# Decoder trunk: a channel norm's mean and variance moved behind and into the third branch's products, the second convolution cut to single blocks

### Which function is being tuned?

```python
def token_mixing(x, buf_a, buf_b, h0, mem_k, mem_v, ...):
    z = x @ w_in + b_in
    z_a, z_b, z_g, q, z_m = jnp.split(z, SPLITS, axis=-1)
    u = z_a[..., :D_A] * jax.nn.sigmoid(z_a[..., D_A:])
    u_full = jnp.concatenate([buf_a, u], axis=1)
    c_a = causal_depthwise_conv(u_full, w_conv_a, b_conv_a)          # width 31, 512 channels
    y_a = jax.nn.silu(layer_norm(c_a, ln_a_g, ln_a_b)) @ w_a_out
    xb_full = jnp.concatenate([buf_b, z_b], axis=1)
    c_b = causal_depthwise_conv(xb_full, w_conv_b, b_conv_b)         # width 4, 1024 channels
    h_seq, h_last = rg_lru(c_b, h0, w_rg_a, b_rg_a, w_rg_x, b_rg_x, lru_lambda)
    y_b = (h_seq * jax.nn.gelu(z_g)) @ w_b_out
    qh = q.reshape(bsz, t, H_C, DH_C)
    s = jnp.einsum('bthd,bmhd->bhtm', qh, mem_k) * (DH_C ** -0.5)
    p = jax.nn.softmax(s, axis=-1)
    o = jnp.einsum('bhtm,bmhd->bthd', p, mem_v).reshape(bsz, t, D_C)
    y_c = o @ w_c_out
    g = jax.nn.sigmoid(z_m).reshape(bsz, t, N_BRANCH, D_MODEL)
    merged = g[:, :, 0] * y_a + g[:, :, 1] * y_b + g[:, :, 2] * y_c
    return (merged @ w_mix_out, ...)
...
def run_layer(l, x, ...):
    x = layer_norm(ALPHA * x + mix, ln1_g[l], ln1_b[l])
    f = swiglu(...) if l % 2 == 0 else moe_swiglu(...)
    x = layer_norm(ALPHA * x + f, ln2_g[l], ln2_b[l])
```

### What was edited?

In the order of gate blocks and sums (`ATTEND`) the mean comes last, behind all eight gate blocks, and the variance leaves it: TensorE makes it after block 3 of `yc`. Splits may be made six ring units ahead instead of four. VectorE skips a tap at four of the blocks that pass (`zb` 4 and 5, `zg` 0 and 5); of the six taps left it does one before the gate blocks and the rest at gate blocks 0 to 2. The second convolution goes by single blocks, six at gate blocks 2 to 7 and two during `yc`. The mean's subtraction and the squares come after the low halves of the attention's output; blocks 0 to 3 of the gated `yc` come before the norm's reciprocal, blocks 4 to 7 after its product with the sigmoid. ScalarE makes its splits for `yc` before it waits for the variance. In the dense sub-layer VectorE gets one increment of an otherwise unused semaphore in each turn of the loop but the first.

```diff
@@ -71,10 +71,11 @@
 TURN = (2, 0, 1)
 
 ATTEND = [("ob", 0), ("g", 2, 0), ("g", 2, 1), ("ot", 0), ("g", 2, 2), ("g", 2, 3), ("ob", 1), ("g", 2, 4),
-          ("mean", 0), ("g", 2, 5), ("ot", 1), ("g", 2, 6), ("g", 2, 7), ("var", 0)]
-MEAN_AFTER = 4
+          ("g", 2, 5), ("ot", 1), ("g", 2, 6), ("g", 2, 7), ("mean", 0)]
+VAR_AFTER = 3
 TAIL, HEAD = T, T + NSAMP
 LAST = 3
+TAPS_FIRST = 1
 SCORES = [0, 1, 2, 3, 8, 4, 5, 6, 7, 9]
 BRANCHES = [(2, "yc"), (0, "ya"), (1, "yb")]
 SEG_A = K_A - 1 + DSEQ
@@ -271,6 +272,8 @@
                 elif n % 2 == 0:
                     p.step([(l, y, n)])
                     p.step([(l, y, n + 1)], (l, y, n // 2), split=True)
+                    if y == "yc" and n == VAR_AFTER - 1:
+                        p.step([(l, "var", 0)])
             if br == 2:
                 for n in range(2 * JB):
                     p.step([(l, "rg", n)], (l, "rg", n // JB) if n % JB == JB - 1 else None)
@@ -596,7 +599,7 @@
         def near(u, step):
 
             return (plan.split[u] < sum(done <= step for done in split_steps) + AHEAD and
-                    u < sum(done <= step for done in plan.unit_done) + 2 * AHEAD)
+                    u < sum(done <= step for done in plan.unit_done) + SLOTS)
 
         def four_samples(v, q):
 
@@ -1022,10 +1025,10 @@
                     elif key[0] == "g":
                         gates_of(2, key[2], None)
 
+                split_for(tile_of(l, "yc", 1).done)
                 made(l, "var", 0)
                 frees(act.activation(dev, bank(l, "var", 0)[:, 0:T], ACT.Sqrt, scale=1.0 / D_A,
                                      bias=eps_c[:, 0:1]), l, "var", 0)
-                split_for(tile_of(l, "yc", 1).done)
                 act.wait_ge(lna_norm, l + 1)
                 for n in range(JA):
                     act.activation(sg[:, n], ca[:, n], ACT.Sigmoid, scale=col(l, "ln_a_g", n),
@@ -1326,19 +1329,17 @@
                .then_inc(spl_ready, 1)
 
             for l in range(DEPTH):
-                def conv_b(j0):
-
-                    for j in (j0, j0 + 1):
-                        emptied(dve, l, "zb", j)
+                def conv_b(j):
+
+                    emptied(dve, l, "zb", j)
                     for k in range(K_B):
-                        for j in (j0, j0 + 1):
-                            w = col(l, "w_conv_b", K_B * j + k)
-                            for out, in_ in ((cb[:, j, 0:SEQ], zb[:, j, k:k + SEQ]),
-                                             (samp(cb[:, j, SEQ:T]), seg_b(j, k, DSEQ))):
-                                if k == 0:
-                                    ins = dve.tensor_scalar(out, in_, w, col(l, "b_conv_b", j), ALU.mult, ALU.add)
-                                else:
-                                    ins = mac(out, in_, w, out)
+                        w = col(l, "w_conv_b", K_B * j + k)
+                        for out, in_ in ((cb[:, j, 0:SEQ], zb[:, j, k:k + SEQ]),
+                                         (samp(cb[:, j, SEQ:T]), seg_b(j, k, DSEQ))):
+                            if k == 0:
+                                ins = dve.tensor_scalar(out, in_, w, col(l, "b_conv_b", j), ALU.mult, ALU.add)
+                            else:
+                                ins = mac(out, in_, w, out)
                         if k < K_B - 1:
                             link(ins)
                         else:
@@ -1409,27 +1410,27 @@
                         largest(n)
                     if key == (l, "zg", 5):
                         probabilities()
+                    if key not in ((l, "zb", 4), (l, "zb", 5), (l, "zg", 0), (l, "zg", 5)):
+                        tap(taps.pop(0))
+                for _ in range(TAPS_FIRST):
                     tap(taps.pop(0))
-                for k in taps:
-                    tap(k)
                 def samples_lo(q):
 
                     dve.wait_ge(oh_ready, (H_C + 2) * l + H_C + q + 1)
                     frees(dve.tensor_tensor(four_samples(oTl, q), diagonal(bank(l, "ot", q)),
                                             four_samples(oTh, q).bitcast(F32), ALU.subtract), l, "ot", q)
 
+                blocks_b = list(range(JB))
                 for n in range(KT):
                     split_at(l, "g", 2, n)
-                    if n == 3:
+                    if n == 1:
+                        tap(taps.pop(0))
                         samples_lo(0)
-                    if n in (0, 1, 2, 6):
-                        conv_b({0: 0, 1: 2, 2: 4, 6: 6}[n])
-                    if n == MEAN_AFTER + 1:
-                        filled(dve, l, "mean", 0)
-                        dve.wait_ge(conv_a_tap, K_A * (l + 1))
-                        frees(mac(ca[:], over(bank(l, "mean", 0)[:, 0:T], JA), -1.0 / D_A, ca[:]), l, "mean", 0)
-                        emptied(dve, l, "mean", 0)
-                        dve.tensor_tensor(sg[:], ca[:], ca[:], ALU.mult).then_inc(dev_ready, 1)
+                    for _ in range((2, 1, 1)[n] if n < 3 else 0):
+                        if taps:
+                            tap(taps.pop(0))
+                    if 2 <= n < KT:
+                        conv_b(blocks_b.pop(0))
 
                 for n in range(H_C):
                     dve.wait_ge(oh_ready, (H_C + 2) * l + n + 1)
@@ -1437,7 +1438,26 @@
                                             ALU.subtract), l, "o", n)
                 samples_lo(1)
 
+                filled(dve, l, "mean", 0)
+                dve.wait_ge(conv_a_tap, K_A * (l + 1))
+                frees(mac(ca[:], over(bank(l, "mean", 0)[:, 0:T], JA), -1.0 / D_A, ca[:]), l, "mean", 0)
+                emptied(dve, l, "mean", 0)
+                dve.tensor_tensor(sg[:], ca[:], ca[:], ALU.mult).then_inc(dev_ready, 1)
                 split_at(l, "yc", 1)
+                conv_b(blocks_b.pop(0))
+                split_at(l, "yc", 3)
+
+                def gated_c(n):
+
+                    split_at(l, "yc", n)
+                    filled(dve, l, "yc", n)
+                    emptied(dve, l, "g", 2, n)
+                    frees(dve.tensor_tensor(mg[:, n], bank(l, "yc", n)[:, 0:T], gz[:, n], ALU.mult), l, "yc", n)
+
+                conv_b(blocks_b.pop(0))
+                assert not blocks_b and not taps
+                for n in range(VAR_AFTER + 1):
+                    gated_c(n)
                 emptied(dve, l, "var", 0)
                 link(dve.reciprocal(dev, dev))
                 dve.tensor_tensor(ca[:], ca[:], over(dev, JA), ALU.mult).then_inc(lna_norm, 1)
@@ -1451,12 +1471,8 @@
                     dve.wait_ge(sa_lin, JA * l + j + 1)
                     dve.wait_ge(lna_sig, JA * l + j + 1)
                     dve.tensor_tensor(sa[:, j], sa[:, j], sg[:, j], ALU.mult).then_inc(lna_done, 1)
-                split_at(l, "yc", 5)
-                for n in range(KT):
-                    split_at(l, "yc", n)
-                    filled(dve, l, "yc", n)
-                    emptied(dve, l, "g", 2, n)
-                    frees(dve.tensor_tensor(mg[:, n], bank(l, "yc", n)[:, 0:T], gz[:, n], ALU.mult), l, "yc", n)
+                for n in range(VAR_AFTER + 1, KT):
+                    gated_c(n)
 
                 for j in range(JA):
                     dve.wait_ge(sah_ready, JA * l + j + 1)
@@ -1567,6 +1583,7 @@
                         emptied(dve, l, "u", f)
                         if f:
                             hidden_lo(f - 1)
+                            dve.sem_inc(dve_placed, 1)
                     hidden_lo(FT - 1)
                     split_for(last_rows(l, "down", FT))
                     residual(2 * l + 1, l, "down")
@@ -1936,12 +1953,14 @@
                         for j in range(JA):
                             ins = product(bank(l, "mean", 0)[:, 0:T], ones[:], ca[:, j], j, JA)
                         step(ins)
-                    else:
-                        pe.wait_ge(dev_ready, l + 1)
-                        take(pe, l, "var", 0)
-                        for j in range(JA):
-                            ins = product(bank(l, "var", 0)[:, 0:T], ones[:], sg[:, j], j, JA)
-                        step(ins)
+
+                def variance():
+
+                    pe.wait_ge(dev_ready, l + 1)
+                    take(pe, l, "var", 0)
+                    for j in range(JA):
+                        ins = product(bank(l, "var", 0)[:, 0:T], ones[:], sg[:, j], j, JA)
+                    step(ins)
 
                 for br, yk in BRANCHES:
                     for n in range(KT if br != 2 else 0):
@@ -1964,9 +1983,11 @@
                             h, low = parts(pe, l, yk, n // 2)
                         half = slice(512 * (n % 2), 512 * (n % 2) + 512)
                         blocks((l, yk, n), hi, lo, T, kt=4, unit=(h[:, half], low[:, half]))
+                        if br == 2 and n == VAR_AFTER:
+                            variance()
                     if br == 2:
 
-                        pe.wait_ge(conv_b_done, 4 * (l + 1))
+                        pe.wait_ge(conv_b_done, JB * (l + 1))
```

### What did one profiled run look like?

The page is one execution under the profiler, slowest core; times in us unless marked ns, Lnnn a source line. Parts: engine busy times, 40 slices in busy tenths (PEclk is TensorE's granted clock), DMA queues, the critical chain, the costliest instruction groups (busy, mean ns, idle before and its releaser), DMA issues.

```text
span 1918.6 us, 30252 instructions
## 1 busy us (share of the span) xinstructions
PE 1806.6 (94%) x11495; PEld 1564.9 (82%) x11496; DVE 1454.7 (76%) x2067; ACT 1050.2 (55%) x1191; POOL 132.1 (7%) x159
## 2 busy tenths in 40 slices
PE   7998999899999999899979999999999999999993
PEld 7887899799987989789957777878787888888782
DVE  6998686665535899868576667888888888886766
ACT  4453654534334535374354566677777676765553
POOL 1110000000000111000012001020202020100000
PEclk9999999999999999999989999999999999999997
DMA  7564344344443554534336669999999999996763
GB/s 265 201 227 180 110 143 145 111 175 154 144 143 114 192 202 167 188 134 142 132 137 254 270 250 390 360 354 357 348 355 351 362 347 376 331 384 218 277 241 90
DMA packets 119393, 447.10 MB, mean 233 GB/s; under 512 B 11056, under 2 KB 11184, under 8 KB 118784
## 3 DMA queue, kind: packets, MB, share of 16 engines
q1 hardware_dynamic: 112288, 424.45, 59.9%
q0 software_dynamic: 7008, 21.34, 3.5%
HBM read 435.68 MB, written 12.67 MB: 234 GB/s over the span
## 4 chain that ended last, share of the span: by engine, by line
PE 39%; issue 4%; DVE 3%; ACT 2%; DMA 2%; SPq 0%; POOLq 0%; DVEq 0%; ACTq 0%; POOL 0%
PE psum L2053 11%; PE psum L2054 11%; PE psum L2055 11%; PE psum L2077 2%; ACT wph L639 2%; DMA e_ring<-experts 1%; DVE wpl L645 1%; PE psum L1767 1%; PE psum L2109 1%; PE psum L2118 1%; DVE hT L1711 0%; DMA out_acc<-arena,rows_out 0%; DVE stats L1201 0%; DVE arena L1704 0%; DMA x<-out_acc 0%
## 5 line engine op out<-in xcount | busy, mean ns | idle before, releaser
L645 DVE TENSOR_TENSOR wpl<-e_ring,wph 128x2048 fp32r<-128x2048 f32 x269 | 607.3, 2291 | 95.0 <-ACT wph L639 93.8
L639 ACT CAST wph<-e_ring 128x2048 fp32r<-128x2048 f32 x269 | 502.3, 1904 | 136.9 <-DMA e_ring<-experts 68.9
L589 DVE TENSOR_TENSOR wl<-ring,wh 128x1024 fp32r<-128x1024 f32 x234 | 285.3, 1224 | 202.6 <-ACT wh L583 201.8
L1781 PE MATMUL psum<-xTh,wh 128*128 128x320 f32 x1184 | 377.4, 319 | 38.7 <-DVE wl L589 22.8
L1782 PE MATMUL psum<-xTl,wh 128*128 128x320 f32 x1184 | 371.8, 314 | 0.0
L1783 PE MATMUL psum<-xTh,wl 128*128 128x320 f32 x1184 | 371.6, 314 | 0.0
L583 ACT CAST wh<-ring 128x1024 fp32r<-128x1024 f32 x234 | 243.5, 1046 | 156.6 <-PE psum L1802 71.2
L2053 PE MATMUL psum<-wph,xe 128*128 128x512 f32 (+1 forms) x768 | 296.3, 386 | 9.2 <-issue 5.3
L2054 PE MATMUL psum<-wph,xe 128*128 128x512 f32 (+1 forms) x768 | 291.0, 379 | 0.0
L2055 PE MATMUL psum<-wpl,xe 128*128 128x512 f32 (+1 forms) x768 | 289.6, 377 | 0.0
L1781 PEld LDWEIGHTS psum<-xTh,wh 128*128 128x128 f32 x1184 | 227.8, 192 | 51.5 <-DVE wl L589 32.1
(11 more groups left out here) (323 smaller groups left out, 2260.9 us busy)
## 6 DMA issues: line engine op xcount, KB each, us to landing
e_ring<-experts SPq DMA_DIRECT2D x264, 1024.0 KB, 6.0
ring<-stream SPq DMA_DIRECT2D x274, 512.0 KB, 3.2
lnp<-rows POOLq DMA_DIRECT2D x4, 1024.0 KB, 6.0
x<-x POOLq DMA_DIRECT2D x3, 512.0 KB, 5.6
arena<-x0T SPq DMA_DIRECT2D x2, 640.0 KB, 5.9
o_a<-arena POOLq DMA_DIRECT2D x2, 540.0 KB, 8.1
o_k<-arena POOLq DMA_DIRECT2D x2, 512.0 KB, 6.4
o_v<-arena POOLq DMA_DIRECT2D x2, 512.0 KB, 8.4
```

Source lines behind the costliest of these rows:

```text
L589: dve.tensor_tensor(wl[:, q % SPLITS, :], ring[:, u % SLOTS, :], wh[:, q % SPLITS, :].bitcast(F32), ALU.subtract).then_inc(lo_done, 1)
L639: act.copy(wph[:, SLOT_OF[m % NPOS], :], ring_place(m).rearrange("p u c -> p (u c)")).then_inc(hi_e, 1)
L645: dve.tensor_tensor(wpl[:, s, :], ring_place(m).rearrange("p u c -> p (u c)"), wph[:, s, :].bitcast(F32), ALU.subtract).then_inc(lo_e, 1)
L1781: pe.matmul(out, h[:, k], hi[:, k], start=(k == 0), stop=False)
```

### How fast was the old version?

| | |
|---|---|
| time, median of 3 | 1917.92 us (1915.24 to 1921.36) |
| the profiled execution | 1920.39 us, its span 1918.6 us |
| mean granted TensorE clock | 0.978 |
| TensorE matmul busy | 1806.6 us (94%) |
| VectorE busy | 1454.7 us (76%) |
| ScalarE busy | 1050.2 us (55%) |
| GpSimd busy | 132.1 us (7%) |
| HBM traffic | 234 GB/s over the span |

### What was expected?

TensorE was taken to set the pace, stopping for VectorE in the mixing sub-layer. Of about 20 us that could come free, 2 x 4 us for the layers and 2 for the scores gave 10 us: 1908 us, range 1898 to 1917.

### Did it help?

Run time went up by 0.69%.

| | before | changed |
|---|---|---|
| time, median of 5 | 1917.92 us | 1931.08 us (1929.62 to 1932.95) |
| ratio to before, 95% interval | | 1.0069 [1.0054, 1.0084] |
| span of the profiled execution | 1918.6 us | 1931.2 us |
| TensorE, VectorE, ScalarE busy | 1806.6, 1454.7, 1050.2 us | 1812.8, 1455.4, 1048.7 us |

The change made the kernel 13 us slower. VectorE does the same work in all (1455.4 us against 1454.7), so what can differ is the order of the work and the waits in it. The next lines are TensorE's waits in the changed kernel (total, times, longest): first 150 to 205 us in layer 0, then 205 to 225 us, then 761 to 816 and 816 to 862 us in layer 1.

The account below looks back on a forecast made before the run.

Parts of the forecast that it names:

- What VectorE had to do: From 148 us on, VectorE still has some 36 us of taps and blocks and 11 us of splits.
- When it would be done: Low halves of the attention's output come at about 197 us, leaving some 5.5 us of gain per layer.
- spread between the splits: Wide-convolution taps, five in one 12.41 us run before, go between the gate blocks' splits so VectorE makes low halves sooner.
- The stops among the gate blocks: Third branch's gate blocks: TensorE's waits for low halves, 6.9 and 5.4 us, at the most 12.3 us come free.
- The clock: Low granted clock behind the gate-block stops, worth 2.9 us in layer 0 and 1.7 in layer 1; about 5 us could come free.
- Behind `yc`: ScalarE's gate evictions follow its norm work, now later within the branch's output; this takes back 1.5 us per layer.
- the norm's chain inside `yc`: Variance mid-output delays gated output, normed tile's split and evictions, 3 us net per layer: 1924 us; chance of slower 0.09.
- The stops around the scores: TensorE's waits before the gate blocks, around the scores: about 3 us could come free, 2 us counted in the sum.

### Why was the prediction wrong?

The prediction was 1908 us (1898 to 1917), faster. The kernel took 1931.08 us, 1.0069 [1.0054, 1.0084] of before.

**The main cause.** The change put VectorE's work in an order that makes VectorE late for branch C's output (`yc`), and TensorE waits for it. The wide convolution has a tap of 2.45 us at each block that passes. The change skips it at four blocks, and so three taps, 7.4 us in a layer, leave the stretch from 95 to 145 us, where VectorE's work fell from 45.97 to 38.14 us and TensorE gained next to nothing, and land in the stretch behind the attention's probabilities, where VectorE sets the pace. Put into the kernel before by themselves, the late taps made it 1930.09 us, 1.0065 [1.0049, 1.0082], nearly the whole loss. Put back where they were, with the rest of the change kept, they made it 1921.98 us, 9 of the 13 us. In the changed kernel the order adds a second cost. Ahead of the third gate block's split (the subtraction that makes the low half of that block's weights, and so needs their load) VectorE runs three taps and then stands idle for 6.73 us until the load lands, with five taps queued behind. The Trainium skill, TensorE: Matmul & The Clock Gate, section Architectural detail, states that VectorE's queue is strict FIFO; the trace agrees: five taps that needed no load began only behind that split, the first at 166.06 us. With two more of these taps moved ahead of the gate blocks the kernel took 1922.31 us. With all taps back in place and the single blocks of the second convolution at gate blocks 0 to 5 instead of 2 to 7, so that hardly a wait of VectorE is left without work, it took 1905.99 us, with the norm's move, the single blocks and the wider window all kept. The stop of 6.35 us in front of `yc` was 1.7 us there, and `yc` began at 195.58 us instead of 205.54 us.

**What VectorE had to do: right. When it would be done: wrong, and this is the step that failed.** The prediction put 36 us of taps and blocks and 11 us of splits behind 148 us, had the low halves of the attention's output, which `yc` needs, at about 197 us, and took from that a gain of 5.5 us a layer. The work was that, but the sum took VectorE as never idle. With the idle 6.73 us they began at 202.39 us and ended at 204.00 us, and `yc` began at 205.54 us against 205.25 us before: no gain was left. The prediction called the taps "spread between the splits" a gain and did not ask what would fill the wait for the split's load, which the run of five taps in the kernel before had filled but for 0.67 us.

**`yc` was taken to wait for the low halves alone.** Its first block takes the PSUM bank of the mean's sums, and so waits for the mean's subtraction too, which VectorE does last: another 1.5 us. With the norm's move alone the stop in front of `yc` was 1.7 us, against 1.4 us before.

**The stops among the gate blocks: half right.** The prediction had them, 12.3 us in two layers, as the most that could come free. They fell from 6.9 and 5.4 us to 3.6 and 3.7 us, and the stop in front of `yc` grew from 1.4 us to 6.4 and 6.1 us. A stop moved is not a stop removed while the engine waited for stays behind: with the wider window alone the kernel took 1922.16 us, 1.0019 [1.0009, 1.0029], since the stop of 3.0 us at the first gate block went and that at the fifth grew from 3.9 to 7.0 us.

**The clock: right in kind, booked as a gain only.** The prediction counted up to 5 us for dips behind stops among what could come free. The long stop in front of `yc` has a dip of its own: a granted clock of 0.50, that is 1.2 of 2.4 GHz, over 205 to 211 us, matmuls 0.26 to 0.27 us apart instead of 0.15. From the start of `yc` to that of branch B's products (`rg`) it took 18.9 us; with the norm's move alone, where the stop was 1.7 us, 16.3 us. So the dip costs about 2.6 us in layer 0, and in layer 1 (17.8 us) 1.5 us. In layer 1 the clock fell once more, to 0.79 over 844 to 852 us, behind two stops of 1.3 and 0.6 us in `rg`, and `rg` took some 1.6 us more than in layer 0, where the clock was full behind the same two stops.

**Behind `yc`: named as the way to be slower, and too small in the sum.** The prediction let ScalarE take back 1.5 us a layer and named the norm's chain inside `yc` as the way to be slower, at 3 us net a layer. With the norm's move alone the kernel took 1923.28 us, 1.0022 [1.0013, 1.0032]. From `yc` to the next gate blocks it grew by 4.0 us a layer: 1.9 us are the variance's product, which only moved there from ahead of `yc`, and 2.1 us are new, 1.7 of them stops in `rg` for gated blocks emptied late. This is a real cost of some 5 us in all, but not the main one.

**The stops around the scores, 2 us in the sum: wrong.** From the scores to the transposed probabilities layer 0 lost 1.6 us and layer 1 gained 1.1. That is the wider window's doing: by itself it made the stretch 53.8 and 50.5 us, against 52.0 and 52.1 us before. In layer 0 the two stops of 0.9 us went, and one of 2.1 us came at 131.85 us: TensorE was there sooner, but ScalarE makes its next split behind the exponentials of the scores, at 129.50 us against 129.04 us before. The clock fell to 0.89 over 125 to 135 us. In layer 1 the stop that came was 0.97 us. Why the two layers differ stays open.

**How the parts add up.** By themselves, each against the kernel before measured beside it, late taps cost 12.7 us, the norm's move 5.2 us and the wider window 4.1 us. That is 22 us, and the change costs 13. Without the wider window the changed kernel took 1935.51 us, 17.4 us over before. This is about what late taps and norm cost together (17.9 us), so the single blocks leave nothing that shows there, and the window, which costs 4 us by itself, gives 4 us back in the changed kernel. This holds if the parts add up; why the window turns from cost to gain is not shown. Of the single blocks the trace shows one cost, 2.7 us from start to start and so 5.4 us for two, where a pair takes 5.0; they were not tried apart, nor was their place at gate blocks 0 to 5 without the taps put back.

### What carries over to other kernels?

When work of an in-order engine is moved, write down its queue with the waits in it, and not only the sum of its work: ask for each wait what stands ahead of it to fill the time, and what stands behind it that could have. Work that needs nothing belongs in stretches where the engine has slack or ahead of its longest waits, and what another engine waits for belongs ahead of work that nobody waits for. The Trainium skill, Perfetto Trace Analysis, section Optimization Strategy, says that the most-contended engine can change over the stretches of a kernel; here TensorE was busy 94% of the whole span, and yet in the some 80 us of each layer that the change touches it was VectorE's order that decided between 1931 and 1906 us.

### What was not expected of the hardware?

One size is easy to leave out: behind a stop of 6.35 us TensorE ran at half its clock from the first product on (0.50 over 205 to 211 us), and a stop of 6.35 us thus cost nearly 9 us. A stop need not be that long: behind one of 2.1 us at 131.85 us the granted clock was 0.89 over 125 to 135 us, and two stops of 1.3 and 0.6 us in `rg` had a dip to 0.79 behind them in layer 1 and none in layer 0. In front of `yc`, behind a stop of 1.7 us, the clock stayed at 1.00.
